# A decoder trunk on one core: nine expert tiles issued among the second mixer's last five, twenty tile places and four short experts

**Profiler page.** The page is one execution under the profiler, slowest core; times in us unless marked ns, Lnnn a source line. Parts: engine busy times, 40 slices in busy tenths (PEclk is TensorE's granted clock), DMA queues, the critical chain, the costliest instruction groups (busy, mean ns, idle before and its releaser), DMA issues.

```text
span 1599.7 us, 28423 instructions
## 1 busy us (share of the span) xinstructions
PE 1571.6 (98%) x12246; PEld 907.3 (57%) x12246; DVE 655.2 (41%) x1000; ACT 512.9 (32%) x968; POOL 119.7 (7%) x165
## 2 busy tenths in 40 slices
PE   9999999999999999999999999999999999999997
PEld 8777887888888887888433333333333333333322
DVE  7999547677565895557311110111010110111002
ACT  7788565564445676564200000000000000000000
POOL 5242000206000230000000000000000000000000
PEclk9999999999999999999999999999999999999999
DMA  8444434755544454337999999999999999999996
GB/s 251 159 144 156 132 110 167 223 205 184 185 158 158 159 160 141 122 132 275 425 406 406 415 425 425 425 425 426 425 425 425 425 425 425 425 424 426 425 425 269
DMA packets 125802, 477.66 MB, mean 299 GB/s; under 512 B 9900, under 2 KB 34600, under 8 KB 111464
## 3 DMA queue, kind: packets, MB, share of 16 engines
q1 hardware_dynamic: 124872, 474.07, 75.9%
q0 software_dynamic: 704, 1.70, 0.5%
q10 hardware_dynamic: 96, 0.02, 0.0%
HBM read 474.71 MB, written 1.05 MB: 297 GB/s over the span
## 4 chain that ended last, share of the span: by engine, by line
PE 81%; DVE 9%; DMA 6%; issue 2%; SPq 2%; ACT 1%; POOL 0%; DVEq 0%; ACTq 0%
PE ps L1554 29%; PE ps L1624 13%; PE ps L948 11%; PE ps L950 10%; PE ps L949 10%; DVE ring_lo L2453 3%; DMA ring_d<-in_moe_w_down 2%; DMA spare_place<-in_moe_w_gate 2%; DMA ring_h<-in_moe_w_gate 2%; SPq L706 1%; PE ps L1225 1%; PE ps L941 1%; DVE turned L2711 1%; PE ps L1197 1%; DVE z L2669 1%
## 5 line engine op out<-in xcount | busy, mean ns | idle before, releaser
L1554 PE MATMUL ps<-ring_h,xe 128*32 128x448 f32 x3520 | 341.3, 540 | 1.5 <-DMA ring_h<-in_moe_w_up 1.1
L1624 PE MATMUL ps<-ring_d,aT 128*32 128x512 f32 x2240 | 247.7, 593 | 4.8 <-DMA ring_d<-in_moe_w_down 4.7
L1554 PEld LDWEIGHTS ps<-ring_h,xe 128*32 128x32 f32 x3520 | 113.8, 110 | 215.3 <-issue 209.3
L2453 DVE TENSOR_TENSOR ring_lo<-ring,hi_m 128x1024 fp32r<-128x1024 f32 x160 | 190.2, 1231 | 31.8 <-ACT hi_m L1798 31.3
L950 PE MATMUL ps<-hi_m,xT_lo 128*128 128x512 f32 (+1 forms) x528 | 202.6, 384 | 0.0
L1798 ACT ACTIVATE hi_m<-ring 128x1024 fp32r<-128x1024 f32 x160 | 160.6, 1054 | 116.4 <-PE ps L950 113.4
L2295 ACT ACTIVATE gates<-ps 128x1344 f32<-128x1344 f32 (+1 forms) x16 | 18.4, 1152 | 484.0 <-PE ps L1554 484.0
L948 PE MATMUL ps<-hi_m,in_hi 128*128 128x512 f32 (+1 forms) x416 | 164.2, 395 | 4.3 <-DVE ring_lo L2453 3.0
L1624 PEld LDWEIGHTS ps<-ring_d,aT 128*32 128x32 f32 x2240 | 70.5, 110 | 168.1 <-issue 155.1
L949 PE MATMUL ps<-ring_lo,in_hi 128*128 128x512 f32 (+1 forms) x416 | 158.9, 382 | 0.0
L3155 DVE TENSOR_TENSOR acts<-ps,gates 128x448 f32<-128x448 f32 x42 | 23.8, 618 | 263.8 <-PE ps L1554 263.8
(11 more groups left out here) (462 smaller groups left out, 1920.3 us busy)
## 6 DMA issues: line engine op xcount, KB each, us to landing
ring_d<-in_moe_w_down SPq DMA_DIRECT2D x111, 1024.0 KB, 23.8
ring_h<-in_moe_w_gate SPq DMA_DIRECT2D x87, 896.0 KB, 23.6
ring_h<-in_moe_w_up SPq DMA_DIRECT2D x81, 896.0 KB, 23.9
ring<-in_w_in SPq DMA_DIRECT2D x50, 1024.0 KB, 5.0
ring<-in_ffn_w_gate SPq DMA_DIRECT2D x22, 512.0 KB, 4.0
ring<-in_ffn_w_up SPq DMA_DIRECT2D x22, 512.0 KB, 4.8
ring<-in_ffn_w_down SPq DMA_DIRECT2D x11, 1024.0 KB, 4.9
memory_place<-in_moe_w_up SPq DMA_DIRECT2D x11, 896.0 KB, 23.7
```

What stands on the lines that cost most here:

```text
L1554: last = nc.tensor.matmul(ps[GROUP * i:GROUP * (i + 1), banks + g, 0:BLOCK].rearrange("p (b j) -> p b j", j=2 * GROUP), xe[:, k, own + GRO ...
L1624: last = nc.tensor.matmul(ps[GROUP * q:GROUP * (q + 1), 4 + half, :], activations(h)[:, 2 * i + odd, GROUP * g:GROUP * (g + 1)], w[:, odd, ...
L2453: V.tensor_tensor(ring_lo[:, n % R, o], ring[:, n % R, o], hi_m[:, m % 2, o].bitcast(F32), ALU.subtract).then_inc(sem("mixer_lo_ready"), 1)
```

**Old kernel.**

- time, median of 3 (lowest to highest): 1599.84 us (1599.15 to 1599.86)
- the profiled execution: its own time / its span: 1601.57 us / 1599.7 us
- TensorE busy: 1571.6 us, 98%
- VectorE, ScalarE busy: 655.2 us (41%), 512.9 us (32%)
- transferred, mean rate: 477.66 MB, 299 GB/s
- granted TensorE clock, mean: 0.997
- the first expert's products begin (chain of waits): 774.24 us

**Computes.**

```python
for i in range(DEPTH):                       # DEPTH = 2
    h = rmsnorm(x, norm_mix[i]); z = h @ w_in[i]
    y_ssm = ssm_branch(...) @ w_ssm_out[i]
    y_att = dilated_attention(...) @ w_att_out[i]
    y_mem = memory_attention(...) @ w_mem_out[i]
    merged = g0 * y_ssm + g1 * y_att + g2 * y_mem
    x = x + merged @ w_o[i]
    h2 = rmsnorm(x, norm_ffn[i])
    x = x + (swiglu(h2, ...) if i % 2 == 0 else moe_swiglu(h2, ...))

def moe_swiglu(h, w_router, w_gate, w_up, w_down):   # 8 experts, D=1024, FE=3584
    top_v, top_i = lax.top_k(t @ w_router, 2)
    gate = sum(one_hot(top_i) * softmax(top_v))
    for e in range(8):
        out += gate[:, e:e+1] * ((silu(t @ w_gate[e]) * (t @ w_up[e])) @ w_down[e])
```

**Patch.** The places become 20: 12 hidden and 8 down, where the former hidden place in the memory buffer becomes a down place of full size. The hidden ring in the mixer's memory begins lower and has nine places instead of eight, and the first nine expert tiles take those. They are issued two behind each of the second mixer's last five loads, one behind the very last; the wait for the attention units moves ahead of the first of them. Every odd position of the expert order is short: four instead of three. The rows that an expert yields are copied once and combined in one float32 matmul, where before they were split into a high and a low part and combined in two.

```diff
     CAP, GROUP = 3 * 32, 32
     FIXED = 1
-    SHORT = (FIXED, NE // 2, NE - 1)
+    SHORT = tuple(range(FIXED, NE, 2))
     SORTED = NE - FIXED
     HALVES, BLOCK = 2 * NE, FE // 8
     WIDE = 4 * BLOCK
-    RH, RD = 12, 7
+    RH, RD = 12, 8
     DOWN_TILES = FE // 2 // (2 * P)
     DOWN_PARTS = ((0, 1, 2), (3, 4, 5, 6))
...
-    IN_DOWN_PLACES = (8, 9, 11, 12, 53, 63)
+    IN_DOWN_PLACES = (9, 10, 11, 12, 13, 16, 32, 42, 55)
     LAST_IN = {("hidden", r): None for r in range(RH)}
-    LAST_IN |= {("down", (r + 2) % RD): None for r in range(RD)}
+    LAST_IN |= {("down", r): None for r in (7, 2, 3, 4, 5, 6, 0, 1)}
...
         lr = buffers(last_ring)
-        part_lo = lr("part_lo", [P, D], F32R)
-        ring_h = renamed("ring_h", [P, RH - 4, WIDE], F32)
+        lr("below_ring", [P, 752])
+        ring_h = renamed("ring_h", [P, RH - 3, WIDE], F32)
         ring_e = lr("ring_e", [P, RM - 1, TILE])
         last_ring.close()
+        gT = mb("gT", [P, KS, SEQ])
...
-            return ring_d[:, r, 0:WIDE] if ring_ == "down" else hidden_tile(r)
+            return down_ring_tile(r)[:, 0:WIDE] if ring_ == "down" else hidden_tile(r)
+
+        def down_ring_tile(r):
+
+            return ring_d[:, r, :] if r < RD - 1 else memory_place[:]
 
         def hidden_tile(k):
 
-            if k < RH - 4:
+            if k < RH - 3:
                 return ring_h[:, k, :]
-            return (memory_place[:], rows_place[:], spare_place[:],
-                    hT[:].rearrange("p k t -> p (k t)")[:, 0:WIDE])[k - RH + 4]
+            return (rows_place[:], spare_place[:], hT[:].rearrange("p k t -> p (k t)")[:, 0:WIDE])[k - RH + 3]
...
+            AMONG_LAST = {MIX_TILES - 5: (0, 1), MIX_TILES - 4: (2, 3), MIX_TILES - 3: (4, 5), MIX_TILES - 2: (6, 7),
+                          MIX_TILES - 1: (8,)}
+            for l in range(L):
+                for i, src in enumerate(mix_tiles(l)):
+                    if l > 0 or i >= R:
+                        load(BASE[l] + i, src)
+                    if l == L - 1 and i in AMONG_LAST:
+                        if i == MIX_TILES - 5:
+                            sp.wait_ge(sem("slot_used"), L * (UNITS + 2))
+                            sp.wait_ge(sem("probsT_ready"), L * UNITS)
+                        for n in AMONG_LAST[i]:
+                            load_hidden(n)
...
-                for n in range(2 * KD) if t == 0 else range(2 * KD * t, 2 * KD * t + KD):
+                for n in range(9, 2 * KD) if t == 0 else range(2 * KD * t, 2 * KD * t + KD):
...
-                    nc.tensor.matmul(ps[:, 3, :], t, part_hi[:, d], start=True, stop=False)
-                    nc.tensor.matmul(ps[:, 3, :], t, part_lo[:, d], start=False, stop=True).then_inc(
+                    nc.tensor.matmul(ps[:, 3, :], t, parts[:, d], start=True, stop=True).then_inc(
                         sem("combined"), 1)
...
-                def high_parts(e):
+                def take_parts(e):
 
                     act.wait_ge(sem("down_tiles_used"), 2 * DOWN_TILES * (e + 1))
                     if e > 0:
                         act.wait_ge(sem("combined"), 4 * combines_before(e))
-                    nc.scalar.activation(part_hi[:], flat_banks(4, 2), ACT.Copy).then_inc(sem("y_hi_ready"), 1)
-
-                def last_high_parts():
+                    nc.scalar.activation(parts[:], flat_banks(4, 2), ACT.Copy).then_inc(sem("parts_ready"), 1)
+
+                def take_last_parts():
 
                     act.wait_ge(sem("combined"), 4 * combines_before(NE - 1))
-                    for half, done in enumerate(("y_half_hi_ready", "y_hi_ready")):
+                    for half, done in enumerate(("parts_ready", "last_parts_ready")):
                         act.wait_ge(sem("down_tiles_used"), DOWN_TILES * HALVES + half)
                         o, r = slice(half * BANK, (half + 1) * BANK), last_rows_of(half)
-                        nc.scalar.activation(part_hi[r, o], ps[r, 4 + half, :], ACT.Copy).then_inc(sem(done), 1)
+                        nc.scalar.activation(parts[r, o], ps[r, 4 + half, :], ACT.Copy).then_inc(sem(done), 1)
...
-                def low_parts(e):
-
-                    dve.wait_ge(sem("y_hi_ready"), e + 1)
-                    V.tensor_tensor(part_lo[:], ps[:, 4:6, :].rearrange("p b n -> p (b n)"), part_hi[:].bitcast(F32), ALU.subtract).then_inc(
-                        sem("y_ready"), 1)
-
                 def find_spots(e):
 
                     if e > 0:
                         dve.wait_ge(sem("dispatchT_done"), e)
                     for c in range(C):
-                        last = V.tensor_scalar(spots[:, c], (slot_at_row_short if e in SHORT else slot_at_row)[:],
-                                               slot_at[:, c, e:e + 1], None, ALU.is_equal)
+                        if e not in SHORT:
+                            last = V.tensor_scalar(spots[:, c], slot_at_row[:], slot_at[:, c, e:e + 1], None, ALU.is_equal)
+                            continue
+                        for half in range(2):
+                            V.memset(spots[:, c, half, last_rows_of(1 - half)], 0.0)
+                            last = V.tensor_scalar(spots[:, c, half, last_rows_of(half)], slot_ramp[:, 0:2 * GROUP],
+                                                   slot_at[:, c, e:e + 1], None, ALU.is_equal)
                     last.then_inc(sem("spots_ready"), 1)
...
-                        elif e > 0:
-                            low_parts(e - 1)
-                    last_rows()
+                    add_rows(NE - 1, NE - 1, ADD_BY_HALVES, gate_at)
```

More of the change, by code:

```diff
@@ L137, in decoder_trunk @@
         xT_lo = renamed("xT_lo", [P, KD, SEQ], F32R)
+        aT_end = renamed("aT_end", [P, 2 * DOWN_TILES, CAP], F32)
         with ExitStack() as idle_hidden:
@@ L173, in decoder_trunk @@
         with ExitStack() as idle_memory:
-            memory_place = buffers(idle_memory)("memory_place", [P, WIDE])
-            slot_at_row_short = buffers(idle_memory)("slot_at_row_short", [P, 2, P])
-        aT_end = renamed("aT_end", [P, 2 * DOWN_TILES, CAP], F32)
+            memory_place = buffers(idle_memory)("memory_place", [P, TILE])
         memT = sb("memT", [P, KD, MEM])
@@ L192, in decoder_trunk @@
         soT_lo = renamed("soT_lo", [P, KS, SEQ], F32R)
-        gT = mb("gT", [P, KS, SEQ])
         last_ring = ExitStack()
         lr = buffers(last_ring)
-        part_lo = lr("part_lo", [P, D], F32R)
-        ring_h = renamed("ring_h", [P, RH - 4, WIDE], F32)
+        lr("below_ring", [P, 752])
+        ring_h = renamed("ring_h", [P, RH - 3, WIDE], F32)
         ring_e = lr("ring_e", [P, RM - 1, TILE])
         last_ring.close()
+        gT = mb("gT", [P, KS, SEQ])
         gT_hi = renamed("gT_hi", [P, KS, SEQ], F32R)
@@ L255, in decoder_trunk @@
         fb = buffers(ffn)
-        ring_d = renamed("ring_d", [P, RD, TILE], F32)
+        ring_d = renamed("ring_d", [P, RD - 1, TILE], F32)
         hi = fb("hi", [P, H, TILE], F32R)
@@ L271, in decoder_trunk @@
             acts = buffers(at_work)("acts", [P, 3, BLOCK])
-            part_hi = buffers(at_work)("part_hi", [P, D], F32R)
+            parts = buffers(at_work)("parts", [P, D])
             rows_place = buffers(at_work)("rows_place", [P, WIDE])
@@ L298, in decoder_trunk @@
         spill = fb("spill", [P, NE])
-        spotsT = fb("spotsT", [P, 2, C * P], F32R)
+        spotsT = fb("spotsT", [P, 2, C * P])
         ffn.close()
@@ L559, in decoder_trunk @@
         FIRST_PASS = [COUNT["hidden", r] for r in range(RH)]
-        full_d = [*full, *up_full, sem("last_place_arrived")]
+        full_d = [*full, *up_full, sem("last_place_arrived"), sem("memory_place_arrived")]
         MIXED = BASE[1] + MIX_TILES
         PAIRS = [MIX_TILES + i for i in range(4)] + [MIX_TILES + 3 * f - 1 + i for f in range(2, NF) for i in range(2)]
-        EARLIER = [len(range(r, MIXED, R)) for r in range(R)] + [sum(n % R == r for n in PAIRS) for r in range(R)] + [0]
+        EARLIER = [len(range(r, MIXED, R)) for r in range(R)] + [sum(n % R == r for n in PAIRS) for r in range(R)] + [0, 0]
         ctx.enter_context(nc.allow_non_contiguous_dma(reason="gains and skips by channel: small"))
@@ L619, in _ @@
             sp.dma_start(pos_i[:], positions.rearrange("o (c p) -> p (o c)", p=P)).then_inc(sem("pos_loaded"), 16)
[L620 to L652, removed]
             experts_at = list(range(FIXED))
[L656 to L660, removed]
             first_in_ring = next(n for n in range(2 * KD) if PLACE_OF["hidden", n][0] == "down")
@@ L689, in load_hidden, with load_pair, down_tile, load_order @@
                 sp.dma_start(hidden_place(n), src).then_inc(arrived(("hidden", n))[0], 16)
+            AMONG_LAST = {MIX_TILES - 5: (0, 1), MIX_TILES - 4: (2, 3), MIX_TILES - 3: (4, 5), MIX_TILES - 2: (6, 7),
[10 more added lines that the diff above has]
+                            load_hidden(n)
+                if l == 0:
+                    n0 = MIX_TILES
```

(55 more changed lines are left out.)

**Estimate beforehand.** The prediction took the weight transfers at 425 GB/s to bound the kernel's end: 1599.84 us, minus 12 for the earlier stream, plus 2.5 for the mixer's delay, gives 1590.3 us, range 1584 to 1597 us.

**Effect.** New time over old: 1.0018, so close to no change.

| | before | after |
|---|---|---|
| time, median of 14 | 1600.84 us | 1603.70 us |
| ratio after / before, 95% interval | | 1.0018 (1.0010 to 1.0025) |
| profiled execution: span | 1599.7 us | 1602.6 us |
| the first expert's products begin | 774.24 us | 777.77 us |
| last tile lands | 1586.56 us | 1588.55 us |

The forecast was 12 us less for the earlier stream and 2.5 us more for the mixer. The kernel became 2.9 us slower instead.

The account below looks back on a forecast made before the run.

Parts of the forecast that it names:

- Idle transfer time can be used: Mixer's last loads: nine expert tiles of 0.918 MB issued between them into idle transfer time, worth 19.4 us at most.
- Some 10 us of gaps: Weight stream between 765 and 870 us: waits for places cost some 10 us, leaving 12 us gained.
- The mixer's delay, 2.5 us: Mixer's last tiles: each slips about 1 us more, the last by 3 to 4; 2.5 us counted on the experts' start.
- The twentieth place: Expert tile places: load order walked through twenty places at the first expert's pace; no separate size given.
- The fourth short expert, "worth nothing": Expert stage: about 36 us less TensorE work, worth nothing at the end with the transfers as the limit.
- The single combine, "hidden", and "about cancels" at the end: Float32 combine: tenths of a microsecond of TensorE each, hidden; at the very end about cancels against a subtraction saved.
- The way to the other side: Mixer's end: tiles land after 11 us instead of 5, experts start 16 us later, 1604 us; slower given chance 0.05.
- The sum: Whole kernel: 1599.84 us less 12 for the stream plus 2.5 for the mixer gives 1590.3 us.

**Why the prediction was wrong.**

**What decided it.** The kernel became 2.9 us slower (ratio 1.0018, 1.0010 to 1.0025). Nine expert tiles were moved into idle transfer time and put the weight stream 12.7 us ahead at 750 us; by 900 us the lead was gone (68.6 MB moved from 720 to 900 us in both kernels), because the tile places were full and a load could only go when the first expert had used a tile. What stayed of the early issue was its cost: it makes the mixer's last weights late, and on the old kernel it alone starts the experts 2.3 us later. With the early issue alone on the old kernel the time was 1603.8 us, 2.8 us longer than before; with it alone taken out of the new kernel 1601.2 us, 2.5 us shorter than the new kernel. With the first expert computed for 64 rows (those beyond are left out), so that it frees a place every 1.5 us instead of 2.26, the same early issue gained 5.0 us (1595.6 against 1600.5 us).

**Idle transfer time can be used: right.** The prediction put the worth of the nine tiles at 19.4 us at most. 405 instead of 225 GB/s in 720 to 750 us is 12.7 us.

**"Some 10 us of gaps", and so 12 us gained: the step that failed.** The prediction walked the load order through the twenty places at the first expert's pace, put some 10 us of gaps between 765 and 870 us, and so let the stream keep a lead of 12 us. Measured, 750 to 900 us miss 17.1 us of full-rate transfer where the old kernel's miss 4.4, and none of the lead is kept. Of the 17.1, 3.7 lie ahead of 775 us, where the queue waited 11.1 us for the last mixer tile to be split before it could issue the tenth expert tile; the prediction had no gap ahead of 765 us. 12.0 lie in 775 to 825 us, 7.5 of them before 795 us: the queue had nothing it could issue from 769.5 to 780.2 us, because the first expert had used no tile yet. The old kernel would have shown the limit: it was itself at 410 GB/s from 775 to 900 us with its queue waiting for TensorE in between, and the prediction read from it only the 1.7 us lost in 780 to 820 us. A stream so held stands at TensorE's progress plus the number of places. A kernel with one place more can be one tile further there, an estimate of 2.2 to 2.5 us at 425 GB/s, less what its first expert begins later (3.5 us here), whatever its stream did before. The lead had nowhere to be kept. With the early issue taken out, and the first expert 0.7 us earlier than in the old kernel, the stream was 3.7 us further at 900 us.

**The mixer's delay, 2.5 us: right in mechanism, and about right in size.** In the new kernel the mixer's last four tiles land after 8.4 us in the median and 10.5 at most, instead of 5.1 and 5.4. The experts start at 776.54 instead of 774.24 us with the early issue alone on the old kernel, and 2.4 us later with it than without it where the first expert is short (776.25 and 773.89 us). Between the new kernel and the one with its early issue taken back it is 4.2 us (777.77 and 773.56 us), of which 1.1 us was there before the first early tile (the first `w_mem_out` load goes at 712.2 instead of 711.1 us).

**The twentieth place: not priced by itself.** With late issue it, its new order and the 0.7 us by which the first expert begins earlier were together worth 3.7 us of transfer by 900 us (0.7 us missed instead of 4.4).

**The fourth short expert, "worth nothing": wrong.** Without it the new kernel took 1608.7 us, 5.0 us more. Two full experts in a row then fill the places again (324 GB/s in 1180 to 1200 us), and TensorE is never idle from 900 to 1500 us. The prediction held the transfers to be the limit in either case. The old kernel's are, with the same two full experts in a row (424 to 426 GB/s in 1160 to 1220 us); in the new one TensorE begins the third expert 4.2 us later and takes 225.9 instead of 222.8 us for the two, by the longer combine pieces. That these two together bring the gap is read from the traces and not isolated by a run.

**The single combine, "hidden", and "about cancels" at the end: hidden only under a condition, and 0.2 us longer up to the last addition.** A combine piece inside the expert stage and the tail of the old kernel, from the last copy out of PSUM (chain of waits: start us, us, what):

```profile
1456.77 0.43 PE ps L1599
1457.21 0.23 PE ps L1600
...
1590.34 0.60 ACT part_hi L2327
...
1590.96 0.69 DVE part_lo L3194
...
1591.79 0.47 PE ps L1644
1592.26 0.25 PE ps L1645
...
1592.60 1.87 DVE x L3142 x3
...
1594.59 0.74 DVE x L3142
```

and of the new one, with a combine piece of the expert stage ahead of it:

```profile
1449.37 1.06 PE ps L1606 x2
...
1592.33 0.60 ACT parts L2332
...
1593.07 3.69 PE ps L1650 x8
...
1596.78 0.75 DVE x L3144
```

From the copy to the start of the last addition it is 4.25 us before and 4.45 us after: a subtraction of 0.69 us is saved, but four float32 matmuls take 3.69 us in a row, where the old kernel's eight were done in 2.1 us, and the additions were what took the time. Over landing to end of span the difference is 0.9 us (13.14 and 14.05 us); the other 0.7 us lie behind the last addition, in the store of the output, and no run isolates them. Inside the expert stage a combine piece takes 1.06 us instead of 0.43 + 0.23 us, 28 times 0.4 = 11 us more TensorE work, hidden only as long as the transfers are the limit.

**Not foreseen: the rate.** From 900 to 1500 us the new kernel moves 254.15 MB instead of 255.04 MB, 0.35% less, which is 2.1 us. Moving the old kernel's hidden ring by 448 bytes, to the new ring's position against multiples of 512 bytes, took 0.59 MB of it and made the kernel 1.8 us slower (ratio 1.0010, 1.0001 to 1.0019). What takes the rest wasn't tried, nor was a move by a full 512 bytes, so that the remainder and not the address itself does it is not shown. The Trainium skill, page DMA: Bandwidth & Descriptors, section How a descriptor splits into AXI transactions, says that a descriptor that doesn't start on a multiple of 256 bytes costs an additional, partly used transaction. The direction agrees with this run; its size doesn't, since one more in 29 would be some 3% on these rows by that page, an estimate, and 0.23% was measured over all, or 0.5% if all of it lies in the 126 of 268 loads that go to the moved ring.

**The way to the other side.** The prediction also named a way to 1604 us: mixer tiles that land after 11 us and experts that start 16 us later. The time came out there and the latest landing near it (10.5 us), but the experts started 3.5 us later and not 16; what cost the time was that none of the lead was kept. That the two times agree is chance.

**The sum.** Early issue +2.5 us, and everything else together zero within the interval: the kernel with the early issue taken back took 1601.2 us against 1601.0 us. The fourth short expert adds nothing to this sum: it keeps away a gap that the old kernel didn't have. In the trace of the kernel with the early issue taken back that zero is 3.7 us gained by 900 us, about 2.1 us lost to the rate and 1.2 us in the tail (14.4 instead of 13.1 us).

**What to carry to other kernels.**

A stream that is ahead is worth only what its buffers can hold: at the first stretch where the consumer is slower than the transfers (here 2.26 us against 2.16 us a tile), its position becomes the consumer's progress plus the number of buffers, and any lead beyond that is lost. Look in the old trace whether that limit already binds; if it does, count what the change does to the consumer's start and to the number of buffers, and nothing else. Ask also which of the other loads the moved transfers delay, and time the move of a full-rate stream's buffers by itself, or leave them where they stood against 512 bytes.

**What the runs showed of the hardware.**

- A queue at its full rate moved 0.23% less when eight of nineteen destinations started at a multiple of 64 instead of 512 bytes in the partition (254.45 instead of 255.04 MB in 600 us), in rows of 7168 bytes. One shift was run, by 448 bytes.
- A 1 MB load with two 0.9 MB loads of the same queue issued ahead of each such load landed after 6.2 to 10.5 us instead of 4.9 to 5.4 us.
- Loads that each wait for a tile to be used moved 360 GB/s in 795 to 825 us, though a tile of 0.918 MB is used every 2.26 us, which would be 406 GB/s. One of them waited 7.6 us for its own place there, and those behind it in the queue waited with it.
